# Bias, scaling and operand copies redistributed between the engines of a 1-core fp32 kernel, with constant matmuls ahead of five transposes

**Trace summary.** How to read it: one execution, slowest core, us unless ns; L and a number is a source line. 1 busy time by engine, 2 the same in 40 slices (tenths; PEclk the granted TensorE clock), 3 DMA queues, 4 the chain that set the end, 5 groups by cost and what they waited for, 6 DMA issues and landing times.

```text
span 2387.2 us, 29580 instructions
## 1 busy us (share of the span) xinstructions
PE 2009.8 (84%) x12486; PEld 1360.6 (57%) x12486; DVE 978.4 (41%) x1667; ACT 728.4 (31%) x1168; POOL 48.5 (2%) x51
## 2 busy tenths in 40 slices
PE   6999767877777887777779699979989899989987
PEld 3556313333432433332335399758879799785686
DVE  3534322112221222123434344567754645554476
ACT  4323121101110111113111243444444544543365
POOL 0000000000000000000000000000000000000011
PEclk8989899899989999888889999989989899999999
DMA  9967899999999999999999955416235455350430
GB/s 372 418 230 292 331 411 417 413 413 414 414 414 411 414 415 414 409 404 414 399 408 413 346 190 177 166 44 195 96 124 169 135 182 179 119 188 18 141 126 25
DMA packets 210435, 672.09 MB, mean 282 GB/s; under 512 B 11504, under 2 KB 134512, under 8 KB 152192
## 3 DMA queue, kind: packets, MB, share of 16 engines
q1 hardware_dynamic: 210304, 670.21, 72.9%
HBM read 669.12 MB, written 1.05 MB: 281 GB/s over the span
## 4 chain that ended last, share of the span: by engine, by line
PE 53%; DMA 30%; DVE 11%; ACT 3%; issue 1%; POOL 0%; SPq 0%; DVEq 0%; ACTq 0%; POOLq 0%
DMA ring<-in_w 21%; PE pb L231 12%; PE pb L233 12%; PE pb L232 12%; DMA ring<-in_w_a 6%; PE pb L1775 3%; DVE WB L329 3%; DMA ring<-in_w_in 2%; PE pb L1799 2%; PE pb L770 2%; ACT WB L323 1%; DMA ring<-in_w_mod 1%; PE pb L994 1%; PE pb L964 1%; PE pb L3031 1%
## 5 line engine op out<-in xcount | busy, mean ns | idle before, releaser
L329 DVE TENSOR_TENSOR WB<-ring,WB 128x1024 fp32r<-128x1024 f32 (+3 forms) x370 | 426.5, 1194 | 465.0 <-ACT WB L323 464.4
L323 ACT ACTIVATE WB<-ring 128x1024 fp32r<-128x1024 f32 (+3 forms) x370 | 361.1, 1025 | 726.4 <-DMA ring<-in_w_a 455.1
L231 PE MATMUL pb<-HH,WB 128*128 128x256 f32 (+1 forms) x1680 | 496.4, 295 | 16.9 <-DVE WB L329 5.4
L232 PE MATMUL pb<-HL,WB 128*128 128x256 f32 (+1 forms) x1680 | 485.3, 289 | 0.0
L233 PE MATMUL pb<-HH,WB 128*128 128x256 f32 (+1 forms) x1680 | 484.8, 289 | 0.0
L1775 PE MATMUL pb<-ring,big 128*32 128x512 f32 x2048 | 296.7, 672 | 149.4 <-DMA ring<-in_w 132.7
L231 PEld LDWEIGHTS pb<-HH,WB 128*128 128x128 f32 x1680 | 332.5, 198 | 46.2 <-issue 22.7
L232 PEld LDWEIGHTS pb<-HL,WB 128*128 128x128 f32 x1680 | 332.1, 198 | 2.2 <-issue 2.1
L233 PEld LDWEIGHTS pb<-HH,WB 128*128 128x128 f32 x1680 | 331.6, 197 | 0.0
L1775 PEld LDWEIGHTS pb<-ring,big 128*32 128x32 f32 x2048 | 47.1, 113 | 362.9 <-DMA ring<-in_w 275.8
L1799 PE MATMUL pb<-ring,big 128*32 128x512 f32 x1024 | 165.3, 637 | 56.6 <-DMA ring<-in_w 47.9
(11 more groups left out here) (449 smaller groups left out, 1975.4 us busy)
## 6 DMA issues: line engine op xcount, KB each, us to landing
ring<-in_w SPq DMA_DIRECT2D x384, 1024.0 KB, 14.3
ring<-in_w_a SPq DMA_DIRECT2D x66, 1024.0 KB, 12.0
ring<-in_w_in SPq DMA_DIRECT2D x38, 1024.0 KB, 6.7
ring<-in_w_ada SPq DMA_DIRECT2D x36, 1024.0 KB, 6.5
ring<-in_w_b SPq DMA_DIRECT2D x33, 1024.0 KB, 5.1
ring<-in_w_mod SPq DMA_DIRECT2D x24, 1024.0 KB, 10.6
ring<-in_w_out SPq DMA_DIRECT2D x8, 1024.0 KB, 6.2
ring<-in_b_w_in SPq DMA_DIRECT2D x8, 1024.0 KB, 6.5
```

Of the source, the lines that this page charges most:

```text
L231: pe.matmul(o, l[0], r[0], start=start, stop=False)
L232: pe.matmul(o, l[0], r[1], start=False, stop=False)
L323: act.activation(WB[:, c % 2, 0, x:y], flat[:, x:y], ACT.Copy).then_inc(*A(("high", c, z)))
L329: dve.tensor_tensor(WB[:, c % 2, 1, x:y], flat[:, x:y], WB[:, c % 2, 0, x:y].bitcast(F32), ALU.subtract).then_inc(*V(("low", c, z), *([("f ...
```

**Timings so far.**

| what | value |
|---|---|
| median of 3 runs | 2390.23 us (2387.52 to 2397.26) |
| the profiled execution's own time | 2388.61 us |
| its span | 2387.2 us |
| busy TensorE / VectorE / ScalarE, whole span | 84% / 41% / 31% |
| the chain of work that ended last | TensorE 53%, DMA 30%, VectorE 11%, ScalarE 3% |
| HBM rate over the span | 281 GB/s |
| mean granted TensorE clock | 0.93 |

**Reference program.**

```python
def project(u, w_in, b_in, conv_w, conv_b):
    p = u @ w_in + b_in
    xf = p[..., COL_F:COL_Q]
    qk = jax.nn.silu(dwconv(p[..., COL_Q:COL_V], conv_w, conv_b))     # 3 taps along time
    q, k = to_heads(qk[..., :M_WIDTH]), to_heads(qk[..., M_WIDTH:])   # 4 heads of 256
    v, o = to_heads(p[..., COL_V:COL_O]), p[..., COL_O:COL_GATES]
    ...
# mlstm_scan, each direction:
        num = a[..., None] * jnp.einsum("bhtd,bhde->bhte", qx, C) + jnp.einsum("bhts,bhse->bhte", s, vx)
        den = a * jnp.einsum("bhtd,bhd->bht", qx, n) + jnp.sum(s, axis=-1)
        h = num / jnp.maximum(jnp.abs(den), jnp.exp(-m_t))[..., None]
def merge(y_fourier, h, o, g_f, g_m, head_g, w_four, w_mproj, w_out):
    hn = rmsnorm_2(h.transpose(0, 2, 1, 3), head_g.reshape(M_HEADS, M_HEAD_DIM)).reshape(B, T, M_WIDTH)
    hm = jax.nn.sigmoid(o) * hn
    y = jax.nn.sigmoid(g_f) * (y_fourier @ w_four) + jax.nn.sigmoid(g_m) * (hm @ w_mproj)
    return y @ w_out
def half_ffn(h, shift, scale, gate, g_pre, g_post, w13, w2):
    u = modulate_2(rmsnorm_2(h, g_pre), shift, scale)
    return h + 0.5 * gate * rmsnorm_2(swiglu(u, w13, w2), g_post)
```

**Patch.** Five places get matmuls of the identity with constants into a free PSUM bank, ahead of the transposes of `fa` (3), the mixer (4), `fb` (4), the third block (4) and its second half (1). The first two operands of the `pe_rows` of `fa`, `fb`, `wo2` and `wo3` are copied ahead of the last step of the work before them, and `pe_rows` waits bank by bank. In the mixer ScalarE instead of VectorE adds the bias of the query and key columns into the padded buffers, and scales the first direction's values; VectorE takes the denominators of two token tiles in one instruction. The last head's sigmoid comes ahead of its squares, its transposes come later among the gate branches, and its projections are stepped one at a time. VectorE adds the Fourier bias ahead of the split of one weight chunk. The core of the diff:

```diff
+    def pe_warm(pe, b, n):
+        for _ in range(n):
+            pe.matmul(PB[b][:, :], ident, K[:, 0:512], start=True, stop=True)
...
     def pe_half(pe, F):
+        if F is fa:
+            pe.wait_ge(*at("C_c", 3))
+            pe_warm(pe, 7, 3)
+        else:
+            pe_warm(pe, 3, 4)
         pe_turn2(pe, name, F.xn)
...
         pe_rows(pe, name, F.nt, 22, F.s0 + 22, [2 * i for i in range(F.nt)], lambda n: rb(n, T_), lambda i: 128 * i,
-                lambda n: [("lowR", name, n)])
+                lambda n: [("lowR", name, n)], waits=lambda i, j: [("glu" if i else "silu", name, 10, j)])
...
     def act_half(act, F, sp_):
         for p in range(11):
+            if p == 10:
+                for n in range(2):
+                    act_operand(act, name, n, F.hid[:, n, :], T_, [("glu", name, 0, n)])
...
-        act_operand(act, name, 0, F.hid[:, 0, :], T_, [("glu", name, 10, 1)])
         for n in range(22):
-            if n < 21:
-                act_operand(act, name, n + 1, F.hid[:, n + 1, :], T_, [])
+            if 1 <= n < 21:
+                act_operand(act, name, n + 1, F.hid[:, n + 1, :], T_, [("glu", name, (n + 1) // 2, (n + 1) % 2)])
...
     def pe_mixer(pe):
+        pe_warm(pe, 7, 4)
         pe_turn2(pe, "mx", lambda i: xn_m[:, i, :])
...
         def finish(h):
-            yield
-            yield
-            yield
+            for _ in range(3 if h < 3 else 7):
+                yield
...
         pe_rows(pe, "wo2", 2, 8, o0, [4, 6], lambda n: rb(n, 256), lambda i: 128 * i, lambda n: [("lowR", "wo2", n)],
+                waits=lambda i, j: [("merge" if i else "sigmoid", 3, j, 1)])
...
         def proj(h):
+            def padded(u, b, bi):
+                act.wait_ge(*at("proj", h, u))
+                act.wait_ge(*(at("conv", h, u - 2) if u >= 2 else at("conv", h - 1, u + 2) if h else at("pads_m")))
+                act.activation(pads[u % 2][:, 1:257], PB[u % 2][:, 0:256], ACT.Identity, bias=col(b, bi)).then_inc(*A(("pj", h, u)))
             if h < 4:
-                sp_.upto(chunk_at[(CQ, h)] + 1)
-                for _ in range(8):
-                    yield
...
+                for c0, b, u0 in ((CQ, "b_q", 0), (CK, "b_k", 2)):
+                    sp_.upto(chunk_at[(c0, h)] + 1)
+                    for f in range(2):
+                        yield
+                        yield
+                        yield
+                        padded(u0 + f, b, 2 * h + f)
...
         def finish(h):
+            if h == 3:
+                sigmoid()
             act.wait_ge(*at("hs", h))
...
-            yield
+            if h < 3:
+                sigmoid()
+                yield
+            else:
+                for _ in range(6):
+                    yield
             act.wait_ge(*at("hs_turned", h))
...
         def mlstm(h):
+            act.wait_ge(*at("inverse", h, 0))
+            for t in range(2):
+                act.activation(hs[h % 2][:, t, :], PB[OB[t]][:, 0:256], ACT.Copy, scale=st[:, 48 + t:49 + t]).then_inc(*A(("den", h, 0, t)))
...
-        act_operand(act, "wo2", 0, yTm[:, 0, :], 256, [("yT", 3, 1), ("merged", 3, 2, 1)])
+                if p == 3 and q == 2:
+                    for n in range(2):
+                        act_operand(act, "wo2", n, yTm[:, n, :], 256, [("yT", 0, n), ("merged", 3, 2, 1)])
...
         def fourier():
-            for q in range(2):
-                sp_.upto(s_mix + 2 + q)
-                yield
+            sp_.upto(s_mix + 2)
+            yield
...
                 dve.tensor_tensor(zf[:, i, :], PB[6 + i][:, :], hg[:, 1024:1536], ALU.add).then_inc(*V(*([("zf_out",)] if i else [])))
+            sp_.upto(s_mix + 3)
+            yield
...
         def conv(h, u, dst, ci):
-            dve.wait_ge(*at("proj", h, u))
-            dve.tensor_scalar(pad[:, 1:257], PB[u % 2][:, 0:256], col(bname, bi), None, ALU.add).then_inc(*V(("pj", h, u)))
+            pad = pads[u % 2]
+            dve.wait_ge(*at("pj", h, u))
...
         def mlstm(h):
             for d in range(2):
+                dn = st[:, 48 + 2 * d:50 + 2 * d]
                 for t in range(2):
-                    dve.tensor_copy(dn, o[:, 256:257]).then_inc(*V())
-                    ...
+                    dve.tensor_copy(dn[:, t:t + 1], PB[OB[2 * d + t]][:, 256:257]).then_inc(*V())
...
+                dve.tensor_tensor(dn, dn, gc[:, 1, :, 4 * d + h], ALU.max).then_inc(*V())
+                dve.wait_ge(*last("v"))
+                dve.reciprocal(dn, dn).then_inc(*V(("inverse", h, d)))
                 if d == 0:
                     yield
+                    continue
...
         for h in range(4):
-            both(mlstm(h), proj(h + 1), 4)
+            both(mlstm(h), proj(h + 1), 4 if h < 3 else 1)
...
     def pe_third(pe):
+        pe_warm(pe, 7, 4)
         pe_turn2(pe, "a3", xn3)
...
         pe_rows(pe, "wo3", 3, 8, s_3 + 8, [0, 2, 4], lambda n: rb(n, T3), lambda i: TL[i][2], lambda n: [("lowR", "wo3", n)],
-                order=(2, 0, 1))
+                waits=lambda i, j: [("key", 7, j)] if i == 0 else [("masked", 7, i), ("masked", 7, 0), ("pT3", 7)], order=(2, 0, 1))
...
+        pe_warm(pe, 7, 1)
         pe_turn2(pe, "b3", xn3)
...
-        act_operand(act, "wo3", 0, yT3[:, 0, :], T3, [("y3", 7)])
+            if h == 6:
+                for n in range(2):
+                    act_operand(act, "wo3", n, yT3[:, n, :], T3, [("y3", n)])
...
```

More of the change, by code:

```diff
@@ L2162, in dve_half @@
         for p in range(11):
+            if p == 10:
+                for n in range(2):
+                    dve_operand(dve, name, n, F.hid[:, n, :], T_)
             for q in range(2):
@@ L2175, in dve_half @@
                 dve_decay_input(dve) if F is fa else dve_decay(dve)
-        dve_operand(dve, name, 0, F.hid[:, 0, :], T_)
         for n in range(22):
-            if n < 21:
+            if 1 <= n < 21:
                 dve_operand(dve, name, n + 1, F.hid[:, n + 1, :], T_)
@@ L2462, in pe_mixer @@
                             e.then_inc(*P(("merged", p, q, f), *([("used", c)] if f else [])))
-        pe_rows(pe, "wo2", 2, 8, o0, [4, 6], lambda n: rb(n, 256), lambda i: 128 * i, lambda n: [("lowR", "wo2", n)])
+        pe_rows(pe, "wo2", 2, 8, o0, [4, 6], lambda n: rb(n, 256), lambda i: 128 * i, lambda n: [("lowR", "wo2", n)],
+                waits=lambda i, j: [("merge" if i else "sigmoid", 3, j, 1)])
     def act_mixer(act, sp_):
@@ L2501, in silu @@
                 act.activation(x, x, ACT.Silu).then_inc(*A(*names))
+            def padded(u, b, bi):
+                act.wait_ge(*at("proj", h, u))
+                act.wait_ge(*(at("conv", h, u - 2) if u >= 2 else at("conv", h - 1, u + 2) if h else at("pads_m")))
+                act.activation(pads[u % 2][:, 1:257], PB[u % 2][:, 0:256], ACT.Identity, bias=col(b, bi)).then_inc(*A(("pj", h, u)))
             if h < 4:
-                sp_.upto(chunk_at[(CQ, h)] + 1)
-                for _ in range(8):
-                    yield
-                sp_.upto(chunk_at[(CK, h)] + 1)
-                for _ in range(6):
-                    yield
-                act.wait_ge(*at("conv", h, 1))
-                silu(qTm[z], [])
-                yield
-                yield
+                for c0, b, u0 in ((CQ, "b_q", 0), (CK, "b_k", 2)):
[5 more added lines that the diff above has]
+                        padded(u0 + f, b, 2 * h + f)
+                        if u0 + f == 2:
+                            act.wait_ge(*at("conv", h, 1))
+                            silu(qTm[z], [])
+                        yield
             for c0, hh in ((CV, h), (CO_, h - 1)):
@@ L2525, in finish, with sigmoid @@
             so = sos[h % 2]
+            def sigmoid():
+                act.wait_ge(*at("pj", h + 1, 7))
+                for i in range(2):
+                    act.activation(so[:, i, :], so[:, i, :], ACT.Sigmoid).then_inc(*A(*([("so", h)] if i else [])))
+            if h == 3:
+                sigmoid()
             act.wait_ge(*at("hs", h))
@@ L2587, in act_mixer @@
                 sp_.upto(m0 + 4 * p + q + 1)
-        act_operand(act, "wo2", 0, yTm[:, 0, :], 256, [("yT", 3, 1), ("merged", 3, 2, 1)])
+                if p == 3 and q == 2:
+                    for n in range(2):
+                        act_operand(act, "wo2", n, yTm[:, n, :], 256, [("yT", 0, n), ("merged", 3, 2, 1)])
         for n in range(8):
-            if n < 7:
-                act_operand(act, "wo2", n + 1, yTm[:, n + 1, :], 256, [])
+            if 1 <= n < 7:
+                act_operand(act, "wo2", n + 1, yTm[:, n + 1, :], 256, [("yT", (n + 1) // 2, (n + 1) % 2)])
             if n % 2 == 0:
@@ L2639, in gates @@
             for x in pads:
-                dve.memset(x, 0.0).then_inc(*V())
+                dve.memset(x, 0.0).then_inc(*V(*([("pads_m",)] if x is pads[1] else [])))
             dve.memset(va[0][:, :, 256:257], 1.0).then_inc(*V())
@@ L2691, in fourier @@
                 yield
-        npad = [0]
         def conv(h, u, dst, ci):
@@ L2707, in conv @@
```

(41 more changed lines are left out.)

**Forecast.** From 1350 us TensorE bounds the kernel, with its idle gaps and the lower clock after them to win. Terms sum to -31.5 us; less 4 us for ScalarE, -27 us: 2363 us, 8 in 10 between 2349 and 2377.

**Outcome.** The edit saved 1.6% of the run time.

The changed kernel takes 2350.55 us (median of 4 runs, 2348.8 to 2358.4) against 2393.74 us before on the same chip: a ratio of 0.984, with a 95% interval of 0.982 to 0.9859. That is 34 to 43 us less. The profiled executions have spans of 2387.2 and 2347.0 us, 40.2 us apart.

What follows compares the result with a forecast made beforehand.

Steps and rivals of the forecast that it cites:

- The last head: Mixer's last head: TensorE idles 4.1 us at 1750, up to 2.7 us lost to clock; earlier sigmoids, later transposes: -5 us.
- The additions and scalings taken from VectorE: Mixer heads: VectorE loses four bias additions and two scalings per head, some 3 us, about the longest value wait: -7.5 us.
- the clock at this place and at the attention's output together: With the gaps at 1690 and 2230 us gone, their dips of the granted clock go too: -5 us.
- The early operands: Four starts of pe_rows: waits there go, about half of the 16.5 us TensorE waits for operand halves: -8 us.
- the 3.4 us that the prediction booked for the clock at that place: Gap at 2230 us: a granted clock of 0.66 costs 3.4 us, which goes with the gap.
- The constant products: Five places like 1560 us: they keep the clock up behind the wait for normalised rows, without shortening it: -6 us.
- ScalarE's fixed order: ScalarE reads the projections in its fixed order, so some splits come later: 4 us charged.
- the strongest way to a slower kernel: 16 bias copies each hold ScalarE, delaying weight splits by 2.4 us: 38 us more, ending at 2397 us; slower given 0.04.

**Why the saving was larger than predicted.**

The main cause, shown by taking each part out alone: in the mixer TensorE waits some 17 us less, mostly for VectorE, and the stretches of half clock that lay behind and between these waits went too, worth about as much again. The mixer fell from 326.2 to 293.1 us, which is 33 of the 40 us between the profiled spans; some 17 us of that are waits and 16 us the same matmuls at a clock of 1.00 where it had been 0.87 to 0.97. About 2 of these 16 us lie in the first head, which holds no wait above 0.9 us; why the clock fell there stays open.

- The prediction placed the bound rightly: TensorE's gaps and the clock behind them, past the DMA-bound part. It forecast 2363 us in 2349 to 2377; the measured 2350.55 us lies 1.6 us inside the range and 12 us below the forecast. That it lies inside owes something to luck: terms booked too low by 13 to 16 us stood against terms booked too high by 11 us, and of the 4 us charged for ScalarE about 2 came.
- A term was missing. The move of the Fourier bias ahead of a weight split was described but not priced. With it undone alone the mixer's first part took 65.6 us instead of 59.1: 6.5 us, of which 2.6 are the wait and 3.8 the clock behind it.
- The last head was put at 5 us, for one gap of 4.1 us at 1750 us that earlier sigmoids and later transposes were to fill. With its old order back the stretch took 60.8 us instead of 50.5, so 10.3 us. That gap was a wait for the decay weights, and it hangs on one line, the order in which VectorE takes the last output-gate additions and the decay weights: with that line alone undone the stretch took 7.3 us more. Sigmoid and transposes carry the other 3.1 us, by a second wait, 3.8 us at 1773 us in the kernel before, that the prediction did not count.
- The additions and scalings taken from VectorE were put at 7.5 us, all of the waits for the additions of the values, with 5 us for the clock at this place and at the attention's output together. With the work back on VectorE the stretch to the last head took 151.0 us instead of 137.8: 13.2 us, about half of it waits (4.7 us more for the values, and 2.7 us for VectorE's bias additions) and half a clock of 0.91 to 0.96 in the heads. In the changed kernel 2.8 us of waiting for the values stay.
- The early operands were put at 8 us. The waits at the four starts were 1.9, 2.4, 1.0 and 1.6 us, 6.9 together. With the operands copied late again the kernel took 2357.27 us, and the first half feed-forward, the mixer's output product and the second half feed-forward took 2.1, 2.6 and 1.5 us more: 6.2 us. In the third block's attention they brought nothing: it takes 182.5 us before, 182.2 after and 182.2 with the operands late. The wait of 1.6 us did go there, but two others close ahead of it, 1.5 and 0.9 us, stayed, and the clock was low for longer: 0.50 after against 0.66 before in the 10 us around the start of the output product. So the gap was not gone, and the 3.4 us that the prediction booked for the clock at that place failed.
- The constant products were put at 6 us and brought none. Without all five the kernel took 2351.63 us, ratio 0.9838 against 0.984. They held the clock while the mixer's transposes ran (1.00 instead of 0.54 over 5 us), and the transposes ended sooner; but the next instructions waited for VectorE, the first projection began 4.21 us instead of 4.45 us after the first transpose, and the first 12 matmuls of the projections ran at 0.50 with the products and without. The step that failed is that the products keep the clock up behind the wait, and that a higher clock during the transposes is worth time.
- ScalarE's fixed order was charged 4 us, and the strongest way to a slower kernel (2397 us) rested on late weight splits at each of 16 bias copies. TensorE's waits for the weight split rose from 6.2 to 8.1 us from 1345 us on, in 6 waits instead of 5: about 2 us.

The five parts, each undone alone, give 6.2 + 10.3 + 13.2 + 6.5 + 0 = 36.2 us by stages, against 40.2 us between the spans. Ahead of the first half feed-forward lie 1.2 us, where the change adds nothing but the products. The sum is not exact: with the work back on VectorE three heads took 114.7 us, 2.8 us more than in the kernel before with the same work there, so that part is nearer 10 us than 13. The 3 to 6 us that are left, where parts met or where the clock fell differently between executions, were not separated further.

**What to carry to other kernels.**

Price a wait of a TensorE-bound stage as a range, from its own length to about two and a half times that, for a stretch of half clock may follow it. When VectorE took its last output-gate additions ahead of the decay weights again, 4.1 us of waiting cost 7.3 us; when the Fourier bias came back late, 2.6 us cost 6.5 us; but when a wait of 2.4 us for the first output operands came back, the stage took 2.6 us more and kept its clock. Remove the wait by reordering the engine that releases it, since one piece of VectorE's work ahead of another in its queue was worth 6.5 and 7.3 us here. Ask what ends each gap before counting on a change to fill it. Holding the clock with products of no use brought nothing ahead of transposes that wait for VectorE; where TensorE itself bounds what comes next it was not tried.

**What was unexpected of the hardware.**

The clock also fell where TensorE had hardly waited. Head 0, the first of the mixer's four, holds the same 245 matmuls without a wait above 0.5 us in the changed kernel and in three of the kernels with one part undone, yet takes 33.2 us in the one and 36.3 to 36.4 us in the others. Slices of the run with the last head's old order (columns as above), which differs only in later code:

```profile
1616.75:1619.25 2.50, 2.02 (x13) 1.76 (x13) 2.12 (x9) 1.77 (x2) 0.00 (x0) 0.98 1.10 347
1619.25:1621.75 2.50, 2.50 (x10) 1.76 (x9) 0.88 (x1) 0.00 (x0) 0.00 (x0) 0.50 1.10 349
1621.75:1624.25 2.50, 2.50 (x14) 2.50 (x14) 0.00 (x0) 0.00 (x0) 0.00 (x0) 0.50 1.10 348
```

In the second and third slice TensorE is busy throughout, at half clock, after waits of at most 0.9 us in the 20 us before. The reverse was seen too: a wait of 2.4 us ahead of the mixer's output product was followed by a lower clock in the kernel before (0.83 over 10 us) and by none with the operands copied late again (1.00). What decides it was not found; in head 0 it moves a total by some 3 us, which is why the stages and not the totals carry the verdicts of a few microseconds above.
